# Modulation columns: 2-column selector matmuls in place of transposes and a vector reduction

## The edit

The turn of a copied bank into columns is made in another way. Before, four 128x128 transposes write all 512 columns of a PSUM bank, a VectorE reduction adds the four partial sums of each value, and a second VectorE instruction, chained behind it, adds the bias. After, four matmuls with a constant `SEL` of 128x2 (a one in column s at partitions 32b+s) as the moving operand select and add the partial sums, writing two columns each; one VectorE instruction then adds the bias straight from PSUM. At the end of a first-block layer the four groups share bank 3 instead of four banks, and VectorE waits once for all four. `SEL` comes by one more transfer, the last of ScalarE's queue of constants; the waits on `s_cst` count 12 transfers instead of 11.

```diff
--- before.py
+++ after.py
@@ -134,7 +134,6 @@
 
 QT_BANK = (0, 1, 0, 0, 1, 0)
 MT_BANK = (1, 0, 1)
-TAIL_BANKS = (4, 5, 3, 2)
 
 PASSES = []
 for _p in range(3):
@@ -253,6 +252,7 @@
         NSK = sb("NSK", [P, DEPTH, SWA_H])
         GQ2 = sb("GQ2", [P, DEPTH, 2, DH])
         C32 = sb("C32", [P, KT, 32])
+        SEL = sb("SEL", [P, 2])
         SGC = sb("SGC", [P, 16])
         SSQ = sb("SSQ", [P, 2, NT])
         MS = sb("MS", [P, 64])
@@ -644,6 +644,7 @@
             const(PR1[0:96, :], a["b_mod_2"].rearrange("l (k p) -> (l k) p", p=P))
             const(PR1[96:108, :], a["w_conv_2"].rearrange("l j (k p) -> (l j k) p", p=P))
 
+            const(SEL[:, :], a["selector"])
             assert n_cst[0] == N_CONST
 
             def parameters():
@@ -1183,10 +1184,8 @@
             def mod_column(g, bank):
 
                 l, k = g // 12, 4 * (g % 12)
-                mod = MOD[:, l, k:k + 4, :]
-                parts = PS[:, bank, :].rearrange("p (c b r) -> p c r b", c=4, b=4)[:, :, 0:2, :]
-                link(nc.vector.tensor_reduce(mod, parts, AX_X, ALU.add))
-                tt(mod, mod, PAR[:, 128 + 48 * l + k:132 + 48 * l + k].unsqueeze(2).to_broadcast((P, 4, 2)),
+                tt(MOD[:, l, k:k + 4, :], PS[:, bank, 0:8].rearrange("p (c s) -> p c s", s=2),
+                   PAR[:, 128 + 48 * l + k:132 + 48 * l + k].unsqueeze(2).to_broadcast((P, 4, 2)),
                    ALU.add).then_inc(s_modc, 1)
 
             def mod_out(m, banks):
@@ -1465,9 +1464,13 @@
                 low(4 * t0 + 4)
                 split(L.c_o + 1)
                 split(L.c_o + 2)
+                dve.wait_ge(s_mcol, L.m_o.g + 4)
                 for j in range(4):
-                    dve.wait_ge(s_mcol, L.m_o.g + j + 1)
-                    mod_column(L.m_o.g + j, TAIL_BANKS[j])
+                    g = L.m_o.g + j
+                    tt(MOD[:, g // 12, 4 * (g % 12):4 * (g % 12) + 4, :],
+                       PS[:, 3, 8 * j:8 * j + 8].rearrange("p (c s) -> p c s", s=2),
+                       PAR[:, 128 + 48 * (g // 12) + 4 * (g % 12):132 + 48 * (g // 12) + 4 * (g % 12)].unsqueeze(2)
+                       .to_broadcast((P, 4, 2)), ALU.add).then_inc(s_modc, 1)
                 gain = lambda k: PAR[:, 16 + 8 * l + k:17 + 8 * l + k]
                 ahead(L.c_o)
                 add_group(L.c_o + 1, 0)
@@ -1837,15 +1840,12 @@
                 if signal:
                     last.then_inc(s_used, 1)
 
-            def turn_rows(rows, bank):
+            def mod_column(j, bank):
 
                 for k in range(4):
-                    last = nc.tensor.transpose(PS[:, bank, 128 * k:128 * k + 128], rows[:, 128 * k:128 * k + 128], IDM)
+                    last = mm(PS[:, bank, 2 * k:2 * k + 2], ROWS[:, j, 128 * k:128 * k + 128], SEL[:, :],
+                              start=True, stop=True)
                 last.then_inc(s_mcol, 1)
-
-            def mod_column(j, bank):
-
-                turn_rows(ROWS[:, j, :], bank)
 
             def mod_columns(m, banks):
 
@@ -2076,7 +2076,10 @@
                 half_group(L.c_o, 0, 0, ts=ts)
                 for j in range(4):
                     pe.wait_ge(s_mrow, L.m_o.g + j + 1)
-                    turn_rows(ROWS4[:, j, :], TAIL_BANKS[j])
+                    for k in range(4):
+                        last = mm(PS[:, 3, 8 * j + 2 * k:8 * j + 2 * k + 2], ROWS4[:, j, 128 * k:128 * k + 128],
+                                  SEL[:, :], start=True, stop=True)
+                    last.then_inc(s_mcol, 1)
                 half_group(L.c_o + 1, 0, 1, ts=ts)
                 pe.wait_ge(s_oe, 6 * l + 6 + 1)
                 pe.wait_ge(s_modc, L.m_o.g + 4)
@@ -2321,7 +2324,7 @@
                 mlp(q.mlp, q.c_mlp, q.u + 3, q.m_mlp, None, tiles=q.tile(1, 1, 0))
 
 
-N_CONST, N_ROWS = 11, 11
+N_CONST, N_ROWS = 12, 11
 INPUTS = ["x", "ln1", "w_in", "conv_w", "conv_b", "igate_b", "fgate_b", "mlstm_norm", "moba_q_norm", "moba_k_norm",
           "swa_q_norm", "swa_k_norm", "swa_sinks", "w_out", "ln2", "w_up", "w_down", "c_2", "ctx_2", "c_ctx_2",
           "w_mod_2", "b_mod_2", "g_norm1_2", "g_norm2_2", "w_in_2", "w_conv_2", "g_q_2", "g_k_2", "w_conv_out_2",
@@ -2341,6 +2344,9 @@
     table = shape_constants()
     arrays["constants"] = table
     args["constants"] = nc.dram_tensor("constants", table.shape, F32, kind="ExternalInput").ap()
+    pairs = np.tile(np.eye(32, 2, dtype=np.float32), (4, 1))
+    arrays["selector"] = pairs
+    args["selector"] = nc.dram_tensor("selector", pairs.shape, F32, kind="ExternalInput").ap()
     out = nc.dram_tensor("out", (1, S, D), F32, kind="ExternalOutput").ap()
     build(nc, args, out)
     return run_bass_kernel_spmd(nc, [arrays], core_ids=[0]).results[0]["out"]
```

## What the kernel has to compute

```python
for l in range(DEPTH):                                   # 2 layers
    mod = (jax.nn.silu(c) @ w_mod[l] + b_mod[l])         # [1024] @ [1024, 6144]
    mod_c = (jax.nn.silu(c_ctx)[None] @ w_mod[l] + b_mod[l])
    sh1, sc1, gt1, sh2, sc2, gt2 = jnp.split(mod, 6, axis=-1)
    ...
    h = modulate(x, g_norm1[l], sh1, sc1)                # rms_norm(x) * (1 + sc1) + sh1
    ...
    x = x + gt1 * merge_branches(...)
    x = x + gt2 * sq_relu_mlp(modulate(x, g_norm2[l], sh2, sc2), w_ff1[l], w_ff2[l])
```

## Where the time went without the edit

| quantity | value |
|---|---|
| time, median of 3 runs | 1883.36 us (1883.08 to 1883.89) |
| profiled execution, its own time | 1883.89 us |
| profiled execution, span | 1882.1 us |
| TensorE busy | 1806.0 us (96%) |
| VectorE busy | 1108.8 us (59%) |
| ScalarE busy | 915.5 us (49%) |
| DMA | mean 182 GB/s, queue 1 at 55.5% of 16 engines |
| chain that ended last | PE 89%; DVE 5%; ACT 2%; issue 1%; POOL 1%; DMA 1% |

### Profiler output for the unedited kernel

How to read it: one execution, slowest core, us unless ns; L and a number is a source line. 1 busy time by engine, 2 the same in 40 slices (tenths; PEclk the granted TensorE clock), 3 DMA queues, 4 the chain that set the end, 5 groups by cost and what they waited for, 6 DMA issues and landing times.

```text
span 1882.1 us, 26172 instructions
## 1 busy us (share of the span) xinstructions
PE 1806.0 (96%) x11114; PEld 1546.6 (82%) x11114; DVE 1108.8 (59%) x1271; ACT 915.5 (49%) x1211; POOL 38.4 (2%) x32
## 2 busy tenths in 40 slices
PE   7899999989899999999999999999999999989998
PEld 6768999777799988776899997778999887768997
DVE  4866555476755555466655655667555655666554
ACT  5455444354544444464544544646444545545442
POOL 0000000000000000000000000000000000000000
PEclk9999999999999999999999999999999999989999
DMA  7465556653655666654665556536565656344562
GB/s 245 135 210 161 189 182 197 203 179 133 226 180 182 198 201 210 216 181 153 204 193 187 179 180 201 186 106 221 182 190 190 224 162 218 126 143 157 179 195 74
DMA packets 228091, 342.47 MB, mean 182 GB/s; under 512 B 9764, under 2 KB 118664, under 8 KB 227848
## 3 DMA queue, kind: packets, MB, share of 16 engines
q1 hardware_dynamic: 226928, 339.45, 55.5%
q10 hardware_dynamic: 1048, 1.36, 0.2%
HBM read 339.74 MB, written 1.05 MB: 181 GB/s over the span
## 4 chain that ended last, share of the span: by engine, by line
PE 89%; DVE 5%; ACT 2%; issue 1%; POOL 1%; DMA 1%; ACTq 0%; DVEq 0%; POOLq 0%
PE PS L1760 15%; PE PS L1761 14%; PE PS L1762 14%; PE PS L1802 9%; PE PS L1803 9%; PE PS L1804 9%; DVE LO L1113 1%; PE PS L2176 1%; PE PS L2146 1%; PE PS L2199 1%; PE PS L2128 1%; PE PS L2187 1%; PE PS L2147 1%; PE PS L2148 1%; PE PS L2129 1%
## 5 line engine op out<-in xcount | busy, mean ns | idle before, releaser
L1113 DVE TENSOR_TENSOR LO<-RAW,HI 128x2048 fp32r<-128x2048 f32 (+1 forms) x274 | 621.6, 2276 | 430.1 <-ACT HI L619 429.3
L619 ACT CAST HI<-RAW 128x2048 fp32r<-128x2048 f32 (+1 forms) x274 | 516.0, 1892 | 258.5 <-PE PS L1762 222.4
L1802 PE MATMUL PS<-AH,HI 128*128 128x256 f32 x1424 | 407.3, 286 | 3.1 <-DVE AL L1558 1.8
L1803 PE MATMUL PS<-AL,HI 128*128 128x256 f32 x1424 | 405.1, 284 | 0.0
L1804 PE MATMUL PS<-AH,LO 128*128 128x256 f32 x1424 | 404.9, 284 | 0.0
L1802 PEld LDWEIGHTS PS<-AH,HI 128*128 128x128 f32 x1424 | 275.7, 194 | 6.9 <-issue 5.2
L1803 PEld LDWEIGHTS PS<-AL,HI 128*128 128x128 f32 x1424 | 275.6, 194 | 1.1 <-issue 0.5
L1804 PEld LDWEIGHTS PS<-AH,LO 128*128 128x128 f32 x1424 | 275.3, 193 | 0.0
L1760 PE MATMUL PS<-HI,AH 128*128 128x512 f32 (+2 forms) x704 | 255.5, 363 | 0.0
L1760 PE MATMUL PS<-HI,HIDH 128*128 128x512 f32 x640 | 250.1, 391 | 0.0
L1762 PE MATMUL PS<-HI,AL 128*128 128x512 f32 (+2 forms) x704 | 249.9, 355 | 0.0
(11 more groups left out here) (267 smaller groups left out, 1863.7 us busy)
## 6 DMA issues: line engine op xcount, KB each, us to landing
RAW<-in_w_ff SPq DMA_DIRECT2D x96, 1024.0 KB, 5.4
RAW<-in_w_in SPq DMA_DIRECT2D x80, 1024.0 KB, 5.2
RAW<-in_w_mod SPq DMA_DIRECT2D x48, 1024.0 KB, 5.1
RAW<-in_w_up SPq DMA_DIRECT2D x32, 1024.0 KB, 5.5
RAW<-in_w_down SPq DMA_DIRECT2D x32, 1024.0 KB, 5.0
RAW<-in_w_o SPq DMA_DIRECT2D x12, 1024.0 KB, 5.0
RAW<-in_w_out SPq DMA_DIRECT2D x8, 1024.0 KB, 5.9
RAW<-in_w_attn_out SPq DMA_DIRECT2D x6, 1024.0 KB, 5.1
```

What stands on the lines that cost most here:

```text
L619: return nc.scalar.copy(dst, src)
L1113: tt(LO[:, c % RAW_N, 0:n], RAW[:, c % RAW_N, 0:n], HI[:, NTH[c] % HL_N, 0:n].bitcast(F32), ALU.subtract).then_inc(s_lo, 1)
L1802: mm(o, wh, ah[:, j, :], start=j == 0, stop=False)
L1803: mm(o, wh, al[:, j, :], start=False, stop=False)
```

## Expected

The prediction took TensorE to bound the kernel where the change acts. From 1883.4 us it took 0.6 us (TensorE) and 0.4 us (a wait for VectorE), and added 0.4 us (start): 1882.8 us, range 1880.6 to 1885.0 us.

## On the chip

The edit cost 0.92% of the run time.

The changed kernel took 1900.99 us (median of 4, 1900.02 to 1901.66) beside 1883.62 us of the kernel before (1883.08 to 1884.38): the ratio is 1.0092, 95% interval 1.0075 to 1.0109, so 17.4 us slower. The profiled execution took 1899.04 us, its span is 1897.2 us, 15.1 us over that of before.

A forecast was written before the change was run, and what follows sets the result against it.

The forecast's parts named there:

- TensorE's time per product: At the 96 turns: a narrow plain 32-bit product takes 0.098 us against 0.104 us for a transpose, saving 0.6 us or nothing.
- VectorE: At the column adds: 24 reductions go, freeing 4 us or somewhat more; 0.4 us of one 0.9 us TensorE wait is saved.
- The rival in which all of VectorE's time would reach TensorE: Splits behind the columns are late more often than waits show: 4.0 us saved, 1879.2 us; below 1879.6 us had chance 0.09.
- The start: At the kernel's start: the twelfth transfer stands on the chain ahead of ScalarE's table load and squares, adding 0.4 us.
- The layer ends' single wait: At the layer end VectorE starts only after the fourth group, but with half the instructions is done about when it was.

## Review

### Why the prediction was wrong

The forecast was 1882.8 us, 0.6 us under the kernel before; measured were 1900.99 us, 17.4 us over it. The main cause: a plain 32-bit product is carried out as two recorded passes with a weight load each, a transpose as one. 96 products took 23.0 us of TensorE where 96 transposes had taken 12.9 us, on an engine that bounds the kernel. With the same 96 products in fp32r, thus in one pass, and all else of the change kept, the kernel took 1885.07 us beside 1884.69 us of the kernel before: the loss was gone, that of the passes together with a smaller one of TensorE's clock, which came with the two-pass products.

- **TensorE's time per product (the step that failed).** The prediction took 0.098 us for a narrow plain 32-bit product, from "x6" products between 46.05 and 46.64 us. The program has three products there; the trace records each twice. The price was 0.2 us, and the term was about +10 us instead of -0.6: 10.1 us of busy time, 10.0 us from start to start once the half clock inside one row is taken out. That the operand's length doesn't set the pace was right: with 128 columns sixteen products took the same 3.49 us as with two. That the weight load does fits two loads in 0.218 us against one in 0.104 us, but isn't shown apart from the passes. A count against the program would have shown the two records: the plain 32-bit modulation products of one shared line, 32 chunks of four, are 128 in the program and 256 in the trace, while the 96 transposes are 96. The Trainium skill, "FP8 and Floating Point Precision", section "TensorE Precision Notes", says that true FP32 takes four passes through the array. The trace agrees that it is more than one, but shows two records for a product, not four; whether a record holds more than one pass no run here shows.
- **The clock (not in the prediction).** Sixteen two-pass products of two columns in a row occupied TensorE for 3.5 us at one layer end and 4.2 us at the other. Behind the first, and from inside the second on, the granted clock fell from 2.4 to 1.2 GHz, though the engine was busy throughout; a weight product then took 0.43 us for 0.23 us. The traces put 4.8 us on these two places. With selector products at these ends alone the kernel was 10.8 us over the one before; with the same products 128 columns wide, no fall followed and it was 4.5 us over, near the 3.9 us that passes and start explain. The difference, 6.3 us, comes from two comparisons, each against its own runs of the kernel before; the mean clock had a median of 0.983 with the narrow and 0.986 with the wide products. The wide form also uses four banks instead of one, and that part wasn't tried apart. Spread out between weight products, or in one pass (1.7 us in a row), narrow products in a single bank left the clock whole, so the single bank alone doesn't do it; whether passes or length of the row matter stays open. The Trainium skill, "TensorE: Matmul & The Clock Gate", section "What's actually happening", says the gate is set by how busy the array has recently been. The trace agrees that it has two levels, and shows besides that the lower one can follow a row of products in which the profile counts the engine 100% busy.
- **VectorE.** The prediction freed some 4 us of VectorE and let only 0.4 us of it, from one wait of 0.9 us, reach TensorE. That held nearly: 4.4 us of VectorE's time went, and the whole wait of 0.9 us went with it. The rival in which all of VectorE's time would reach TensorE was wrong.
- **The start.** The prediction added 0.4 us for the one more transfer. Right in size: one more issue of 0.37 us stands ahead of the table load, which came 0.49 us later. In the one-pass kernel it is hidden in an excess of 0.4 us that can't be told from zero.
- **The layer ends' single wait.** The prediction had VectorE start only after the fourth group and be done about when it was. Right: its last add ended 0.6 us behind the start of the weight product that follows the row, before 0.7 us, and no wait of TensorE for these adds is seen in the trace after.

The parts for the two profiled executions are 10.0 us passes, 5.2 us clock (an estimate: half of what the time at half clock grew, from 48.6 to 59.1 us), 0.5 us start, less 0.9 us of a wait: 14.8 us of 15.1 us in the spans. The median of the four timed runs lies 17.4 us over; their mean clock was 0.982 to 0.983 where the profiled one had 0.984, which fits a larger share of the clock, but how much of it belongs to the layer ends in those runs stays open. The loss splits by place as well: products at the two ends alone cost 10.8 us, at all other places alone 5.5 us.

### What to carry to other kernels

- Count the records of a row against the instructions of the program before a price per instruction is taken from it. A plain 32-bit product with 128x128 weights costs 0.2 us here however narrow its operand, a transpose or an fp32r product 0.1 us; if a transpose is to become a selector product, let the copy ahead of it round to fp32r, where the precision allows.
- Fewer columns are no gain by themselves: here a plain 32-bit product took as long with 2 as with 128. And a row of narrow two-pass products (sixteen here) can be followed by slower wide ones, as at four layer ends of four with such a row.
- When work is moved, follow every semaphore that it releases: a group of columns turned late also held back a load that nobody would look for.

### What the runs showed of the hardware that was not expected

- A plain 32-bit product with 128x128 weights is two records with a weight load each: sixteen took 3.49 us with 2 columns and 3.49 us with 128. In fp32r sixteen took 1.71 us.
- With sixteen two-pass products of two columns in a row (3.49 and 4.20 us) the granted clock of the 5 us stretch right behind the first row, and of the one that holds the end of the second, was 0.66 and 0.52; with 128 columns it was 1.00 and 1.00. Sixteen transposes in a row left it at 1.00.
- The clock's falls differ between executions of one kernel: the kernel before ranged from 1882.59 to 1888.73 us over 18 runs, at mean clocks from 0.988 down to 0.984.
